# The rank products of two routing stages ahead of the adaLN sums and columns on PE

### What is the reference?

```python
for i in range(DEPTH):                                   # DEPTH = 2, 256 tokens, D_MODEL = 1024
    mod = c_act @ ada_w[i] + ada_b[i]
    sh1, sc1, g1, sh2, sc2, g2 = jnp.split(mod, 6, axis=-1)
    ...                                                  # token mixer, x = x + g1 * m
    h = modulate(rmsnorm(x, norm2_g[i]), sh2, sc2)
    x = x + g2[:, None, :] * hier_moe(h, ...)
fsh, fsc = jnp.split(c_act @ fin_ada_w + fin_ada_b, 2, axis=-1)
return modulate(rmsnorm(x, fin_g), fsh, fsc)

def hier_moe(h, wg, bg, wr, br, w_gate, w_up, w_down):
    glog = ht @ wg + bg
    g_sel = jnp.argmax(glog, axis=-1)
    elog = jnp.take_along_axis((ht @ wr + br).reshape(t, N_GROUPS, EXPERTS_PER_GROUP), g_sel[:, None, None], axis=1)[:, 0]
    top_v, top_i = lax.top_k(elog, 2)
    gate_w = jax.nn.softmax(top_v, axis=-1) * p_g[:, None]
    ...                                                  # assignments sorted by expert
    hid = jax.nn.silu(xb @ w_gate[e]) * (xb @ w_up[e])   # for each block of one expert's tokens
    return hid @ w_down[e]
    ...                                                  # weighted by gate_w and added back to the tokens
```

### What was edited?

In `route` the five rank products move up, directly behind the transposes of the tokens. The columns of part 5 (layer 0) or 13 (layer 1), and in layer 0 the sum of part 6, which stood between transposes and ranks, now follow the ranks. The columns of part 6 stay last. No instruction is added or removed, and no other engine's program changes.

```diff
                 last.then_inc(ht_mm, 1)
-                ada_cols((5, 13)[l])
-                if l == 0:
-                    ada_sum(6)
 
                 pe.wait_ge(mask_ready, l + 1)
                 mask = r32[:, 4, :, :]
...
                 mm(ps[:, 5, P + 2 * NE:P + 3 * NE], ones[:], mask[:, 1, :], start=False, stop=True, **kw).then_inc(rank_mm, 1)
+                ada_cols((5, 13)[l])
                 if l == 0:
+                    ada_sum(6)
                     ada_cols(6)
```

### Where does the old version spend its time?

The page is one execution under the profiler, slowest core; times in us unless marked ns, Lnnn a source line. Parts: engine busy times, 40 slices in busy tenths (PEclk is TensorE's granted clock), DMA queues, the critical chain, the costliest instruction groups (busy, mean ns, idle before and its releaser), DMA issues.

```text
span 1381.6 us, 16484 instructions
## 1 busy us (share of the span) xinstructions
PE 1241.6 (90%) x5852; PEld 755.3 (55%) x5852; DVE 429.1 (31%) x771; ACT 216.2 (16%) x386; POOL 127.9 (9%) x163
## 2 busy tenths in 40 slices
PE   6983998999998999988999979899999889999897
PEld 3872777455444444444457868755554444444445
DVE  2599736511111111111114596641111111111112
ACT  2352333100000000000003261320000000000001
POOL 5184200000000000000000640002000000000000
PEclk9996988999999999999999989899999999999998
DMA  9949356699999999999999956637999999999980
GB/s 356 323 166 388 151 207 282 272 397 421 423 422 421 422 421 422 422 422 421 422 415 399 409 225 262 274 159 326 423 422 421 422 422 422 422 422 421 422 338 31
DMA packets 90396, 491.80 MB, mean 356 GB/s; under 512 B 11224, under 2 KB 22008, under 8 KB 41208
## 3 DMA queue, kind: packets, MB, share of 16 engines
q1 hardware_dynamic: 89768, 491.10, 87.3%
q10 hardware_dynamic: 592, 0.23, 0.1%
HBM read 540.59 MB, written 1.05 MB: 392 GB/s over the span
## 4 chain that ended last, share of the span: by engine, by line
PE 42%; DMA 40%; DVE 10%; ACT 2%; issue 2%; POOL 2%; SPq 1%; ACTq 0%; DVEq 0%; POOLq 0%
DMA wbuf<-in_moe_w_up 38%; PE ps L1435 18%; PE ps L1475 6%; DVE trio L870 5%; PE ps L1404 3%; PE ps L1291 3%; PE ps L1298 2%; PE ps L1460 2%; DMA wbuf<-in_ada_w 1%; PE ps L1330 1%; PE ps L1256 1%; PE ps L1241 1%; PE ps L1367 1%; DVE trio L1158 1%; PE ps L1360 1%
## 5 line engine op out<-in xcount | busy, mean ns | idle before, releaser
L1435 PE MATMUL ps<-wbuf,rowsum 128*64 128x512 f32 x2016 | 456.7, 600 | 61.3 <-DMA wbuf<-in_moe_w_up 50.1
L1435 PEld LDWEIGHTS ps<-wbuf,rowsum 128*64 128x64 f32 x2016 | 213.8, 198 | 299.7 <-issue 293.6
L1475 PE MATMUL ps<-wbuf,V 128*64 128x512 f32 x1056 | 233.9, 595 | 1.4 <-ACT V L678 1.4
L1475 PEld LDWEIGHTS ps<-wbuf,V 128*64 128x64 f32 x1056 | 72.8, 137 | 144.0 <-issue 142.3
L1404 PE MATMUL ps<-sg,V 128*128 128x256 f32 x528 | 127.8, 386 | 2.7 <-DVE V L1122 2.7
L1404 PEld LDWEIGHTS ps<-sg,V 128*128 128x128 f32 x528 | 95.7, 191 | 37.3 <-issue 22.6
L1120 DVE TENSOR_SCALAR sg<-iota,slotof 128x256 f32<-128x256 f32 x33 | 13.7, 414 | 306.1 <-PE ps L1475 306.1
L1109 DVE TENSOR_TENSOR V<-V,ps 128x512 f32<-128x512 f32 x33 | 22.7, 687 | 242.3 <-PE ps L1435 242.3
L1107 DVE TENSOR_TENSOR V<-ps,trio 128x512 f32<-128x512 f32 x33 | 22.8, 692 | 216.4 <-ACT trio L674 216.4
L870 DVE SCALAR_TENSOR_TENSOR trio<-V,par,trio 128x256 f32<-128x256 f32 x150 | 86.6, 634 | 1.1
L678 ACT ACTIVATE V<-ps 128x512 f32<-128x512 f32 x33 | 19.7, 597 | 379.6 <-PE ps L1460 379.6
(11 more groups left out here) (261 smaller groups left out, 1036.7 us busy)
## 6 DMA issues: line engine op xcount, KB each, us to landing
wbuf<-in_moe_w_down SPq DMA_DIRECT2D x140, 1024.0 KB
wbuf<-in_moe_w_up SPq DMA_DIRECT2D x136, 1024.0 KB
wbuf<-in_moe_w_gate SPq DMA_DIRECT2D x132, 1024.0 KB
adabuf<-in_ada_w SPq DMA_DIRECT2D x18, 2048.0 KB
wbuf<-in_ada_w SPq DMA_DIRECT2D x3, 4096.0 KB, 17.9
wbuf<-in_cm_w SPq DMA_DIRECT2D x8, 1024.0 KB
wab<-in_moe_w_gate SPq DMA_DIRECT2D x8, 1024.0 KB
adabuf<-in_fin_ada_w SPq DMA_DIRECT2D x4, 2048.0 KB
```

Source lines behind the costliest of these rows:

```text
L1435: last = mm(ps[SLOTS * j:SLOTS * (j + 1), bank, :], xg[:, SLOTS * j:SLOTS * (j + 1), 4 * h + k], w[j][:, k * F:(k + 1) * F], start=(h == 0 ...
L1475: last = mm(ps[SLOTS * j:SLOTS * (j + 1), 6 + n, :], hidT[:, 2 * h + k, SLOTS * j:SLOTS * (j + 1)], wbuf[:, o:o + 512], start=(h == 0 and ...
```

### What were the times without the change?

| what | us |
|---|---|
| median of 3 runs | 1381.61 (1381.52 to 1382.08) |
| profiled execution, own time | 1383.36 |
| its span in the trace | 1381.6 |
| PE busy | 1241.6 (90%) |
| VectorE busy | 429.1 (31%) |
| ScalarE busy | 216.2 (16%) |
| mean granted PE clock | 0.966 of full speed |
| DMA moved | 491.80 MB, mean 356 GB/s |

### Did it help?

Run time stayed within half a per cent, down by 0.41%.

The changed kernel took 1377.26 us (median of 20 runs, 1374.08 to 1381.00) against 1383.11 us for the kernel before in the same session (20 runs): a ratio of 0.9959, 95% interval 0.9949 to 0.9968. That is 5.7 us less, with 4.4 to 7.1 us as the interval (1383.11 times 0.0041, 0.0032 and 0.0051).

What follows compares the result with a forecast made beforehand. The prediction took a serial chain through logits, mask, ranks, tables, gathers and first expert product to bound the routing stages, with PE's adaLN work standing in it. Its terms, 2.9 + 1.0 + 1.3 = 5.2 us, gave 1376.4 us, range 1374.4 to 1378.6.

Steps and rivals of the forecast that it cites:

- Layer 0's start: Layer 0 routing: ranks copied 5.6 us earlier, first expert product at about 240.5 us instead of 243.43, 2.9 us gained.
- The clock behind the vanished pause: Layer 0, behind the 3.00 us pause: slow clock (0.63 over 4.6 us) cost about 1.7 us; some 1 us returns.
- all 1.3 us pass on: Layer 1 routing: ranks copied at about 882.7 us instead of 884.00; picks still follow the adaLN columns, so 1.3 us gained.
- the shifts reach the end: Weight stream behind both routing stages starts only as PE frees buffers, so 2.9, 1.0 and 1.3 us should reach the end.
- The way to no gain: Layer 0: slow clock in gather and first turn, columns hold gather; only layer 1 gains, 1380.3 us; within 0.2%: chance 0.09.

### Why was the prediction right in its sum and not in its terms?

The forecast was 1376.4 us (1374.4 to 1378.6), 5.2 us less than the 1381.61 us known then; measured were 1377.26 us, 5.7 us less than 1383.11. In the kernel's terms: PE sums a mask into the ranks, from which VectorE and SyncE prepare the gathers (products that sort the tokens by expert) and the first expert turn; the adaLN sum and columns are side work on PE. The main cause of the gain is the first of the forecast's three terms: in layer 0 the first expert turn starts earlier, because VectorE gets the ranks without waiting for the adaLN columns and sum. With the new order in layer 0 alone the kernel took 0.9946 of the time before (0.9930 to 0.9962), 7.5 us less; in layer 1 alone 1.0006 (0.9994 to 1.0017). No gain of layer 1 shows; layer 0 makes the gain.

- **Layer 0's start, forecast 2.9 us: the mechanism was right, its size is a range.** The forecast let the ranks come 5.6 us earlier, and the gathers, held by the adaLN columns, only some 0.5 us. In the profile after the ranks came 5.81 us earlier, the gathers 0.36 us, and the first turn, counted from the logits, 3.29 us (44.36 to 41.07), straight behind the gathers. One reason was wrong: the forecast had the last columns pushed back by the ranks, but the ranks stood ahead of those columns in the old order too. They came later because PE now waits 1.15 us for ScalarE's copy of the adaLN rows, which the ranks covered before, and took 2.79 us instead of 2.00. That the columns hold the gathers is shown by the run with the columns moved between the two gathers: the gathers then started 3.7 us sooner behind the logits than in the profile of the change. That the gathers hold the turn is read from the profile of the change, where no pause is left between them; with the columns moved, the turn waited for SyncE's loads instead. What the forecast took as fixed was the gathers' old length of 17.5 us, and 1.9 us of those were slow clock (17.48 less 15.62). With the new order in layer 0 alone they took 15.62 us at full clock, the turn started 5.79 us earlier, and no slow spell followed, so that the second turn started 7.48 us earlier. So at the second turn layer 0 gave 3.3 us in one trace and 7.5 us in another, by the clock that the gathers and the products behind them met. The changed kernel's own runs spread from 1374.08 to 1381.00 us, 11 up to 1377.45 and 9 from 1378.36 on, which fits two such outcomes; but the kernel before spread as widely (1380.92 to 1388.02), and only the slower was caught in a profile of the change itself, so the mix is argued, not shown.
- **The clock behind the vanished pause, forecast 1 us back: not a gain that follows from the pause.** The turn did go from 15.71 to 14.02 us when its pause of 3.00 us was gone, but in the profile after its down product went from 7.09 to 8.78 us. With the kernel before and its pause filled by three products that nobody reads, the turn took 14.02 us and the down product 8.78, and the time was 0.9999 of before (0.9988 to 1.0011): the slow spell moved. In other traces it did not come back: with the new order in layer 0 alone, and with six such products in layer 0, which pushed the turn back by 2.0 us, turn and down product took 14.02 and 7.09 us. With five in layer 1 a slow spell came in the down product (8.59 us). The Trainium skill ("TensorE: Matmul & The Clock Gate", section "HAM oscillation — how this bites in real kernels") tells of waits between groups of products that let the clock fall, so that the next group starts slow. Layer 0's first turn agrees (0.63 of full clock behind 3.00 us, 1.00 behind 0.51 us); the down product, slow behind a pause of 0.69 us and in other runs fast behind the same one, shows that the last pause alone does not tell.
- **Layer 1, forecast that all 1.3 us pass on: this step failed.** The first turn did start 1.8 us earlier (37.53 to 35.74 us behind the logits), but the pause ahead of it grew from 2.52 to 3.25 us, it took 15.71 us instead of 14.02, and the second turn started after 62.21 us instead of 62.30. In every trace, of either layer, this turn took 15.71 us where its pause was 2.95 to 3.37 us, and 14.02 us where it was 2.52 us or less. With the new order in layer 1 alone and most of the pause before that turn filled, the turn took 14.02 us and the down product 8.60 instead of 7.09: 62.06 us, and 0.9997 of the time before. The old order, too, loses the 1.8 us only when the transposes meet the slow clock: in one run of it they took 3.84 us instead of 5.46, the ranks followed the mask at once, and the turn started after 35.76 us, as in the new order; there it took 15.71 us. Whatever the order, the second turn came 62.1 to 62.3 us behind the logits in every run in which no filler delayed it.
- **That the shifts reach the end: right.** From the second turn of layer 0 to the logits of layer 1 it is 600.8 us before and after, and from the second turn of layer 1 to the end 448.6 and 448.2 us.

The way to no gain that the forecast named came about in part: in the profile after, the slow clock was back in the gather (0.53 of full) and the columns held it, and layer 0 still gave 3.3 us.

That the sum came out near is luck: layer 0 alone gave 7.5 us where the forecast had 3.9 in its two terms, and layer 1 gave nothing that shows where it had 1.3.

What stays open is what sets the next slow spell off where the pause is filled or gone, and so why layer 1 comes back to 62.2 us each time: the runs show that a slow spell can move when the idle time is moved, but not what decides where it comes next.

### What carries over to other kernels?

On an engine that runs in order, put the short product that another engine waits for ahead of longer work that nobody waits for yet; then look at what that longer work holds next (here the gathers), since part of the gain can end there. Count such a gain from a fixed point ahead of it to a fixed point behind the next heavy stretch (here from the logits to the second expert turn), not at the first start that moved: layer 1's start moved 1.8 us and its second turn did not. A saving in slow clock should be booked only if the whole stretch shows it, as filling most of a pause with three products moved the slow spell and saved nothing.

### What did the hardware show that was not expected?

- A spell of slow clock (a mean of 0.53 to 0.63 of full clock over stretches of 4 to 5 us in the traces, so the lower of the two levels, 1.2 GHz, for most of each) costs 1.5 to 1.7 us of expert products and moved with where PE was idle in one pair of runs: from the first turn into the down product, which starts 17.7 us behind the turn's start, when 2.7 us of a 3.0 us pause were filled.
- The same layer 0 program met it in the first gather in one execution (10.09 us at 0.53) and not in another (7.99 us at 1.00), with 4.2 us between them at the second turn (67.55 and 63.35). The Trainium skill ("TensorE: Matmul & The Clock Gate", section "What's actually happening") says that how many products run slow differs between runs of one kernel, and this pair agrees.
- A product of 128x512 by a full 128x128 float32 weight took 0.885 us (5.31 us for six). The 32 gate and up products of a turn (each has two records in the profile, so x64) pass in 13.73 us: two with 64 columns of weights run side by side, and such a pair takes 0.86 us, about as long as one full product.
